# Hybrid diffusion backbone: fourteen jobs of the modulation vectors move from the FFNs into the latent-attention loops

### What is the reference?

```python
for l in range(DEPTH):                      # DEPTH = 2
    mx = split(silu(c) @ ada_w[l] + ada_b[l], 9)        # ada_w[l]: 1024 x 9216
    mc = split(silu(c_ctx) @ ada_w[l] + ada_b[l], 9)
    x = x + 0.5 * mx[2] * swiglu(modulate(rms_norm(x), mx[0], mx[1]), ffn_w_in[l, 0], ffn_w_out[l, 0])
    p = modulate(rms_norm(x), mx[3], mx[4]) @ w_in[l]
    # branches: differential attention | latent attention (8 heads) | Fourier mixing
    x = x + mx[5] * merge_branches(p, ...)
    x = x + 0.5 * mx[8] * swiglu(modulate(rms_norm(x), mx[6], mx[7]), ffn_w_in[l, 1], ffn_w_out[l, 1])
    # the context stream likewise with mc; in the last layer only its keys and values are needed
return rms_norm(x)
```

### What was edited?

Ten jobs go into the latent loop of layer 0 (steps 1, 4, ... 28) and four into that of layer 1 (steps 1, 5, 9, 13), one goes into the second FFN of layer 1; the first FFN of layer 0 keeps six of its eleven, the second none of its ten. In the loops the job's matmuls stand at the end of TensorE's step t, its copy and loads at the end of ScalarE's step t + 1, its turn at the end of TensorE's step t + 2, its bias addition at the end of VectorE's step t + 3. All heads but head 1 write to banks 0 and 1, so that bank 5 is free for the jobs, and a head's projection waits for the head just before it.

```diff
@@ -126,11 +126,16 @@
 
 
     at, a = {}, ADA_FIRST
-    for stage in ((0, 0, (6, 5)), ("pre", 0, 1), ("pre", 0, 2), (0, 1, (6, 4)), ("pre", 1, 0), (1, 0, (6, 0)),
-                  ("pre", 1, 1), ("pre", 1, 2)):
+    for stage in ((0, 0, (6, 0)), ("pre", 0, 1), ("mla", 0, 1, 30, 3), ("pre", 0, 2), ("pre", 1, 0), (1, 0, (6, 0)),
+                  ("pre", 1, 1), ("mla", 1, 1, 16, 4), ("pre", 1, 2), (1, 1, (1, 0))):
         if stage[0] == "pre":
             at[stage] = a
             a += 1
+            continue
+        if stage[0] == "mla":
+            for t in range(*stage[2:]):
+                at[("mla", stage[1], t)] = a
+                a += 1
             continue
         l, k, parts = stage
         for part, n in enumerate(parts):
@@ -765,9 +770,9 @@
 
             def mla_head(l, i):
 
-                u, b = att(l, A_UK + i), 4 * (i % 2)
+                u, b = att(l, A_UK + i), 4 * (i == 1)
                 if i >= 2:
-                    pe.wait_ge(q_ready, done["head"] + i - 1)
+                    pe.wait_ge(q_ready, done["head"] + i)
                 elif i == 1:
                     pe.wait_ge(rb_used, FREE + done["group"] - DIFF_HEADS)
                 for h, cols, k, hi, lo in ((0, width(l < DEPTH - 1), QC, CNh, CNl), (1, slice(0, TOK), KVC, CKh, CKl)):
@@ -808,6 +813,11 @@
                                 slice(h * MLA_VD, (h + 1) * MLA_VD))
                     if mla_fill(l, t) is not None:
                         mla_head(l, mla_fill(l, t))
+                    if ("mla", l, t) in ADA_AT:
+                        pe.wait_ge(q_ready, done["head"] + 2)
+                        ada_job(ADA_AT[("mla", l, t)])
+                    if ("mla", l, t - 2) in ADA_AT:
+                        ada_turn(ADA_AT[("mla", l, t - 2)])
                 done["item"] += len(items)
                 done["pair"] += len(pairs)
                 done["head"] += MLA_HEADS
@@ -1161,7 +1171,7 @@
             def mla_qk(l, h):
 
                 cols = width(l < DEPTH - 1)
-                u, b = att(l, A_UK + h), 4 * (h % 2)
+                u, b = att(l, A_UK + h), 4 * (h == 1)
                 if h >= 2:
                     act.wait_ge(qk_done, done["item"] + (h - 1) * len(item_list(l, 1)[0]))
                 act.wait_ge(mq_ready, MLA_HEADS * l + h + 1)
@@ -1183,6 +1193,8 @@
                     if t >= 2:
                         h, g, tq, _, nk = items[t - 2]
                         copy_transposed(a0 + t - 2, g0 + g, tq, nk)
+                    if ("mla", l, t - 1) in ADA_AT:
+                        ada_stage(ADA_AT[("mla", l, t - 1)])
                 done["item"] += len(items)
                 done["pair"] += len(pairs)
 
@@ -1639,14 +1651,14 @@
 
             def mla_rope(l, h):
 
-                bank = ps[:, 4 * (h % 2), LAT]
+                bank = ps[:, 4 * (h == 1), LAT]
                 used(att(l, A_UK + h), 0)
                 rope_rows(bank[64:MLA_QD], bank[64:MLA_QD], bank[MLA_QD:P]).then_inc(mq_ready, 1)
 
             def mla_qk(l, h):
 
                 cols = width(l < DEPTH - 1)
-                j, b = h % 2, 4 * (h % 2)
+                j, b = h % 2, 4 * (h == 1)
                 done["qhi"] += 1
                 dve.wait_ge(qhi_ready, done["qhi"])
                 nc.vector.tensor_tensor(MQ[0:MLA_QD, j, 1, cols], ps[0:MLA_QD, b, cols],
@@ -1675,6 +1687,8 @@
                         take_output(g0 + g, YM[rows, h // 2, pairs[g][1]], rows)
                     if head is not None:
                         mla_qk(l, head)
+                    if ("mla", l, t - 3) in ADA_AT:
+                        ada_vectors(ADA_AT[("mla", l, t - 3)])
                 done["item"] += len(items)
                 done["pair"] += len(pairs)
 
```

### Where does the old version spend its time?

How to read it: one execution, slowest core, us unless ns; L and a number is a source line. 1 busy time by engine, 2 the same in 40 slices (tenths; PEclk the granted TensorE clock), 3 DMA queues, 4 the chain that set the end, 5 groups by cost and what they waited for, 6 DMA issues and landing times.

```text
span 2417.7 us, 29423 instructions
## 1 busy us (share of the span) xinstructions
PE 2286.6 (95%) x12136; PEld 1887.5 (78%) x12136; DVE 1047.8 (43%) x1786; ACT 854.4 (35%) x1421; POOL 78.3 (3%) x82
## 2 busy tenths in 40 slices
PE   5999999998877999999999999999999987998998
PEld 3778877786755888777787787778887875998998
DVE  3333333565455233452233235233336656456554
ACT  3322222444334222342222234222234444445443
POOL 1000000000000000000000010000000000001001
PEclk8999999999888999999999999999999999998999
DMA  7443343511110222244434334433224211454453
GB/s 293 154 154 144 141 150 136 181 59 38 55 34 33 90 102 92 75 178 162 150 129 157 137 113 175 162 136 113 98 77 174 88 59 66 153 170 148 171 196 122
DMA packets 63620, 306.10 MB, mean 127 GB/s; under 512 B 6400, under 2 KB 12288, under 8 KB 39424
## 3 DMA queue, kind: packets, MB, share of 16 engines
q1 hardware_dynamic: 54272, 237.12, 27.9%
q10 hardware_dynamic: 9216, 67.11, 7.2%
HBM read 298.97 MB, written 5.24 MB: 126 GB/s over the span
## 4 chain that ended last, share of the span: by engine, by line
PE 68%; DVE 4%; ACT 1%; issue 1%; DMA 1%; POOL 0%; DVEq 0%; ACTq 0%
PE ps L472 19%; PE ps L473 19%; PE ps L474 19%; PE ps L688 2%; PE ps L494 2%; DVE w_lo L1351 1%; PE ps L680 1%; PE ps L795 1%; PE ps L507 1%; PE ps L525 1%; PE ps L657 0%; PE ps L837 0%; PE ps L659 0%; PE ps L660 0%; PE ps L839 0%
## 5 line engine op out<-in xcount | busy, mean ns | idle before, releaser
L1351 DVE TENSOR_TENSOR w_lo<-w_raw,w_hi 128x1024 fp32r<-128x1024 f32 (+5 forms) x516 | 513.5, 1003 | 822.4 <-ACT w_hi L929 821.3
L929 ACT CAST w_hi<-w_raw 128x1024 fp32r<-128x1024 f32 (+5 forms) x516 | 445.7, 871 | 1145.5 <-PE ps L474 1111.8
L472 PE MATMUL ps<-xn_hi,w_hi 128*128 128x512 f32 (+1 forms) x2208 | 802.1, 363 | 21.7 <-DVE xn_lo L1407 10.9
L473 PE MATMUL ps<-xn_hi,w_lo 128*128 128x512 f32 (+1 forms) x2208 | 790.6, 358 | 0.0
L474 PE MATMUL ps<-xn_lo,w_hi 128*128 128x512 f32 (+1 forms) x2208 | 790.3, 358 | 0.0
L472 PEld LDWEIGHTS ps<-xn_hi,w_hi 128*128 128x128 f32 x2208 | 421.4, 191 | 108.6 <-issue 44.8
L474 PEld LDWEIGHTS ps<-xn_lo,w_hi 128*128 128x128 f32 x2208 | 420.8, 191 | 61.3
L473 PEld LDWEIGHTS ps<-xn_hi,w_lo 128*128 128x128 f32 x2208 | 421.2, 191 | 57.9
L472 PE MATMUL ps<-split_scratch,w_hi 128*128 128x512 f32 (+1 forms) x976 | 351.9, 361 | 0.3 <-issue 0.2
L473 PE MATMUL ps<-split_scratch,w_lo 128*128 128x512 f32 (+1 forms) x976 | 349.7, 358 | 0.0
L474 PE MATMUL ps<-split_scratch,w_hi 128*128 128x512 f32 (+1 forms) x976 | 349.4, 358 | 0.0
(11 more groups left out here) (146 smaller groups left out, 1583.4 us busy)
## 6 DMA issues: line engine op xcount, KB each, us to landing
w_raw<-in_up SPq DMA_DIRECT2D x88, 1024.0 KB, 4.8
ada_w<-in_ada ACTq DMA_DIRECT2D x64, 1024.0 KB, 7.8
w_raw<-in_merge SPq DMA_DIRECT2D x48, 768.0 KB, 4.3
w_raw<-in_dn SPq DMA_DIRECT2D x32, 768.0 KB, 4.8
w_raw<-in_dn SPq DMA_DIRECT2D x32, 640.0 KB, 4.2
w_raw<-in_proj SPq DMA_DIRECT2D x20, 1024.0 KB, 4.8
w_raw<-in_wout SPq DMA_DIRECT2D x16, 512.0 KB, 3.7
scratch<-in_ada SPq DMA_DIRECT2D x6, 1024.0 KB, 7.3
```

The lines of the kernel that those rows point to most:

```text
L472: nc.tensor.matmul(out, w_hi, hi, start=first, stop=False)
L473: nc.tensor.matmul(out, w_lo, hi, start=False, stop=False)
L929: nc.scalar.copy(wh[:, u % 2, h, 0:w], raw[:, u % RAW, h, 0:w]).then_inc(hi_ready, 1)
L1351: nc.vector.tensor_tensor(wl[:, u % 2, h, 0:w], raw[:, u % RAW, h, 0:w], wh[:, u % 2, h, 0:w].bitcast(F32), ALU.subtract).then_inc(split_r ...
```

### What were the times without the change?

| | |
|---|---|
| runs | 2421.96 us median (2417.33 to 2422.12) |
| profiled execution | 2419.54 us, span 2417.7 us, mean granted clock 0.975 |
| TensorE busy | 2286.6 us (95%) |
| VectorE busy | 1047.8 us (43%) |
| ScalarE busy | 854.4 us (35%) |
| chain that ended last | TensorE 68%, VectorE 4%, ScalarE 1% |
| ada matmuls L494, rows from `ada_w` | 68.2 us busy |
| turns L507 | 36.3 us busy |

### What was expected?

Where the jobs leave, the kernel was taken as bound by TensorE. From 2422 us, 39 us saved in the FFNs and 18 us charged in the loops gave 2401 us, range 2386 to 2413.

### What happened to the run time?

Change in run time: -0.26%.

The kernel with the change takes 2414.48 us (median of 8 runs, 2411.42 to 2418.00) against 2420.65 us before (8 runs): ratio 0.9974, interval 0.9965 to 0.9983. It is 6 us faster; 2401 us was forecast.

A forecast was written before the change was run, and what follows sets the result against it.

The forecast's parts named there:

- The saving in the FFNs: In the FFNs: fourteen jobs net leave TensorE's full stream at 2.8 us each, 39 us off the path.
- about half the jobs' time as hidden: In the latent loops: half the jobs' time hidden, half lengthening the loop; with ScalarE and VectorE work charged some 18 us.
- TensorE idled some 50 us in the stretches of the loops: Around the latent loops: TensorE idles 32 and 20 us, just enough for the 39 us, but not in the right places.
- the sentence on the slower side: First latent loop: jobs need loads and the previous job's vectors; chain grows 4.5 us each, 63 against 39, 2446 us; slower 0.04.
- busier loops might be granted more: In the latent loops: busier TensorE may get a higher clock, which could give back some microseconds.
- The new banks and their new wait: At the next head's projection: the scores just ahead have already had the new wait, so it costs nothing.
- ScalarE's copy and load issues: On ScalarE in the loops: a 0.59 us copy per job between two exponentials, plus two load issues, within the 18 us.

### Why was the prediction wrong: the idle time was there, but the jobs waited for VectorE and stood beside it?

**The saving in the FFNs was nearly right.** I took 2.8 us a job and 39 us in all. TensorE's stream is full there, and the FFNs gave 43.5 us net for fourteen jobs: 5 jobs less made one FFN 15.95 us shorter, 10 less made another 29.08 us shorter, and one more made the last 1.55 us longer.

**The step that failed is the price in the latent loops: "about half the jobs' time as hidden", 18 us.** It was 39.6 us, 2.8 us a job and not 1.3: the first loop went from 125.5 to 153.6 us with ten jobs, the second from 76.5 to 87.9 with four. I had read right that TensorE idled some 50 us in the stretches of the loops, and that this bunches behind the fills, but I priced it as an average. I never followed what a job itself waits for there, and never laid the steps of the jobs over the steps of the waits.

**The main cause of what the forecast missed is a wait of the jobs themselves.** I named the vectors of the job before only in the sentence on the slower side. A job's matmuls wait for the bias addition of the job before, and VectorE does that at the end of its step, at some steps behind the whole switch to the next head; with a job every three steps seven of ten waited in the first loop, 12.6 us in all. The idle time ahead of the scores fell from 24.0 to 11.3 us, but it had only moved to the jobs: TensorE idled 28.8 us in this loop with ten jobs and 31.3 us with none. With the addition moved ahead of the switch, and nothing else, the kernel took 2400.8 us in place of 2414.48, and the first loop 140.5 us in place of 153.6: 5.7 us less idle time and 7.4 us less busy time for the same matmuls, at a clock of 0.90 and not 0.84. This is about half of the first loop's growth, and about what the kernel lacked to the 2401 us of the forecast. That the two times agree is in part luck: the loops still took some 23 us and not 18, and the FFNs gave 43.5 us and not 39.

**The place of the jobs is the second cause, and the larger one for what the change could have gained.** In the first loop the large wait, 2.6 to 2.9 us ahead of the scores, comes once per head, at every fourth step (5, 9, 13, ... 25): VectorE is then busy with the next head, and maximum and exponential come late. The jobs stood at every third step (1, 4, 7, ... 28), so just two (13 and 25) met a wait of that row, and those were kept back themselves; in the second loop all four stood at odd steps and the recurring waits of 1.4 to 1.6 us at even ones. In these timelines TensorE keeps the order of the program, so a job behind a wait delays all that follows and fills nothing of it; one step ahead of a wait it hid a part (with the early addition the wait of step 17 was 1.60 us and not 2.74). With seven jobs in the first loop, one per head, exactly at the wait, the loop took 126.2 us, 0.75 us more than with none. With the same seven one step later it took 138.9 us, and the idle time ahead of its scores was 23.1 us, as good as the 24.0 us without any job, though no job waited. In the second loop four jobs cost 1.2 us at the waits and 8.0 us beside them. The whole kernel took 2386.33 us with the jobs at the waits and 2414.48 us as changed, though three jobs fewer had left the FFNs.

**The clock did not help as hoped.** I thought that busier loops might be granted more. With ten jobs more the first loop had 0.84 as before; seven of the ten jobs took 2.8 to 3.6 us where a job at the full clock takes 1.86, and only two took 1.85. It had 0.90 with the bias addition early, 0.91 with seven jobs at the waits, and 0.86 with the same seven beside them. Its two levels are 1.2 and 2.4 GHz. The Trainium skill (the page "TensorE: Matmul & The Clock Gate", section "HAM oscillation — how this bites in real kernels") describes a kernel in which each group of matmuls waits for its loads: the wait puts the clock back, and the next group starts at the low level. By that rule, the trace agrees where the wait is one for VectorE: ahead of the job that waited 2.76 us the clock was 0.99, over the job it was 0.52, and the job took 3.51 us; with the early addition the job of the same step followed the outputs directly and took 1.85 us. A wait alone doesn't settle it, though: of two jobs that had each waited 1.26 us, in the kernel with seven jobs at the waits, one took 1.86 us and the other 3.12 us.

**What held.** The new banks and their new wait cost nothing, as forecast: alone on the kernel before they gave a ratio of 1.0001. ScalarE's copy and load issues, which I had charged, can't be a large part of the loss: the eleven jobs at the waits had them all and the two loops grew by 2 us together.

What is left open: how the 15 us that ten jobs still cost the first loop with the early bias addition divide into places and clock, as no run held the clock fixed. The clock also differs where nothing in the loop does: the second loop with the same four jobs took 87.9 us at 0.90 in the changed kernel and 84.5 us at 0.94 in the one whose first loop had seven jobs one step behind the waits. The loops' lengths come from one profiled execution each. No run joined the early bias addition with the jobs at the waits.

### What carries over to other kernels?

Filler hid well here only at the instruction that waits, and only where it didn't wait much longer itself. Before moving independent work (filler) into a pipelined loop, list the wait of every step over a full period, take a period for the filler that fits the loop's (here one per head, not one per three items), and put it directly ahead of the waiting instruction; also trace the filler's own chain (here a small addition on VectorE) and put its last link ahead of the long work of that engine.

### What did the runs show of the hardware?

TensorE's granted clock made the filler's place count twice. The eight matmuls of a job took 1.86 us at a granted clock of 1.00 and 3.51 us at 0.52. The first loop had 94.2 us of TensorE work in 125.5 us at a mean clock of 0.84, and with seven jobs at the waits 107.0 us in 126.2 us at 0.91: 12.8 us more, where seven jobs at the full clock are 18.7 us (1.86 us each and 0.81 us for the turn). The releaser that the trace names (the instruction said to have ended a wait) can be the wrong one of several: the job's wait of 2.76 us was put down to VectorE's low parts of the next head's keys, which had ended almost a microsecond before; the small addition that ended 0.10 us ahead of the job was the real one, as moving it showed.
